# Normalisation and the gate chain of a hybrid layer placed inside the input projection

### What is the reference?

```python
h = rms_norm(x, norm_gain) * (1.0 + sc_a) + sh_a
aq, ak, av, ao, ag, bq, bk, bv, cq, ck, cv = split(h @ w_in + b_in)
qB, kB = rms_norm(bq, b_q_gain), rms_norm(bk, b_k_gain)     # groups of 64 columns
qC, kC = rms_norm(cq, c_q_gain), rms_norm(ck, c_k_gain)     # groups of 32 columns
qB, kB, qC, kC = (apply_axial_rope(a) for a in (qB, kB, qC, kC))   # latent tokens only
# mLSTM, one chunk:
b = cumsum(log_sigmoid(f))
dmat = where(tri, b[:, None] - b[None, :] + i[None, :], -inf)
m_row = maximum(b + m, dmat.max(-1))
m_new = maximum(b[-1] + m, (b[-1] - b + i).max(-1))
s = (q @ k.T) * exp(dmat - m_row[:, None])
```

### Which lines change?

The slices that hold the columns of the gates, B and C come first (IN_ORDER), those of the mLSTM's queries and keys last. Inside the loop over slices VectorE does, behind the move of a bank, a share of the gate chain or of the normalisation; TensorE multiplies the ten diagonals between the tiles; ScalarE does the logs, roots and exponentials between its splits of weights. The masked matrices (cm) take the place of X in SBUF, so X goes out to DRAM before the projection and comes back before the output projection. The barrier between projection and normalisation moves behind the normalisation; the transposes of queries and keys stand behind it.

```diff
+IN_ORDER = (2, 3, 4, 5, 6, 0, 1)
+DIAGS = {(2, 0): (0, 1), (2, 1): (2, 3), (2, 2): (4, 5), (2, 3): (6, 7), (3, 0): (8,), (3, 1): (9,)}
...
-        cm = HT.rearrange("p (d t h s) -> p d t h s", d=2, t=NT, h=4)
+        cm = AR[:, A_X:A_X + NT * D].rearrange("p (d t h s) -> p d t h s", d=2, t=NT, h=4)
...
# TensorE, in the loop over slices n and tiles t
                         V.close(ins)
+                        for u in DIAGS.get((n, t), ()):
+                            dg_t.next(pe)
+                            ps = V.open(pe)
+                            V.close(pe.matmul(ps[:, :].rearrange("p (h s) -> p h s", h=4), ones, dg[u % 2],
+                                              start=True, stop=True))
                     wi_read[-1].append(V.filled.n)
+                    if n == 1:
+
+                        lf_t.next(pe)
+                        ps = V.open(pe)
+                        pe.matmul(ps[:, 0:20], CON[:, C_TRIF:C_TRIF + P], lf[:, 0:20], start=True, stop=True)
+                        pe.matmul(ps[:, 20:40], CON[:, C_TRIB:C_TRIB + P], lf[:, 20:40], start=True, stop=True)
+                        V.close(pe.matmul(ps[:, 40:80], ones, lf[:, :], start=True, stop=True))
                 barrier()
...
# VectorE
+                def row_tops(u):
+                    seg, d, t = au[u]
+                    mask = CON[:, (C_MF, C_MB)[d]:(C_MF, C_MB)[d] + P]
+                    ps = V.take(v)
+                    tt(cm[:, d, t], ps[:, :].rearrange("p (h s) -> p h s", h=4),
+                       mask.unsqueeze(1).broadcast_to([P, 4, P]), ALU.add)
+                    V.give(v.tensor_reduce(topv[:, d, t, :], ps[:, :].rearrange("p (h s) -> p h s", h=4), AX_X, ALU.max))
+                    if u + 2 < len(au):
+                        diag(u + 2)
+                    v.drain()
+                    v.tensor_reduce(rowv[:, d, t, :], cm[:, d, t], AX_X, ALU.max)
...
                 for n in range(IN_SLICES):
+                    c0 = IN_ORDER[n] * IN_W
                     for t in range(NT):
                         ps = V.take(v)
-                        V.give(tt(PR[:, t, n * IN_W:(n + 1) * IN_W], ps[:, 0:IN_W],
-                                  ROWS[:, R_BIN + n * IN_W:R_BIN + (n + 1) * IN_W], ALU.add))
+                        V.give(tt(PR[:, t, c0:c0 + IN_W], ps[:, 0:IN_W], ROWS[:, R_BIN + c0:R_BIN + c0 + IN_W], ALU.add))
...
                             tt(WIL[i][:, :, :], WIR[i], WIH[i][:, :, :].bitcast(F32), ALU.subtract).then_inc(wi_split, 1)
-                barrier()
...
+                        for u in DIAGS.get((n, t), ()):
+                            row_tops(u)
+                        if (n, t) == (1, 0):
+                            v.drain()
+                            forget_signs()
+                        if (n, t) == (1, 3):
+                            log_forget()
+                        if (n, t) == (1, NT - 1):
+                            input_gates()
+                        if (n, t) == (3, 3):
+                            scan()
+                        if n == 3:
+                            b_squares(t)
+                            if t == NT - 1:
+                                v.drain().then_inc(group_squares, 1)
+                        if n == 4:
+                            if t == 0:
+                                reciprocals(0, 10)
+                            scaled(t, BQ, 0, 10, R_GB)
+                            if t in (1, 2):
+                                roped(t, BQ, B_GROUPS, 16, C_RB, btmp)
+                        if n == 5:
+                            c_squares(t)
+                            if t < 2:
+                                roped(t + 3, BQ, B_GROUPS, 16, C_RB, btmp)
...
+                        if n == 6:
+                            if t == 0:
+                                reciprocals(10, 26)
+                            scaled(t, CQ, 10, 26, R_GC)
+                            if t > 0:
+                                roped(t, CQ, C_GROUPS, 8, C_RC, ctmp)
+                            v.drain().then_inc(qk_ready, 1)
...
+                barrier()
...
# VectorE, before the output projection's results are added to X
+                v.wait_ge(x_home, 16 * (layer + 1))
...
# ScalarE, in the loop over slices, behind the high part of slice n
+                    if n == 2:
+
+                        sg_t.next(a)
+                        a.activation(lft[:, :], lft[:, :], ACT.Exp)
+                        a.drain()
+                        a.activation(lft[:, :], lft[:, :], ACT.Ln, bias=ones[:, 0:1]).then_inc(softplus_ready, 1)
+                    if n == 5:
+
+                        gs_t.next(a)
+                        a.activation(groot[:, :, 0:10], gss[:, :, 0:10], ACT.Sqrt, bias=eps, scale=1.0 / 64)\
+                            .then_inc(group_roots, 1)
+                        ma_t.next(a)
+                        a.activation(args[:, 0:160], args[:, 0:160], ACT.Exp).then_inc(ml_exps, 1)
+                        for u in range(len(au)):
+                            key_weights(u)
...
# transfers
+                if layer == 0:
+                    sp.wait_ge(setup_in, 16 * 3)
+                sp.dma_start(io["x"], X).then_inc(x_spilled, 16)
...
-                    sp.dma_start(WIR[n % 2].rearrange("p k n -> p (k n)"), io["w_in"][layer, n]).then_inc(wi_in[n % 2], 16)
+                    sp.dma_start(WIR[n % 2].rearrange("p k n -> p (k n)"), io["w_in"][layer, IN_ORDER[n]]).then_inc(wi_in[n % 2], 16)
...
                     load(io["w_out"][layer, n], KD * 512)
+                sp.dma_start(X, io["x"]).then_inc(x_home, 16)
```

More of the change, by code:

```diff
@@ L282, in hybrid_step @@
         H0 = 768
-        SQ = AR[:, W0:W0 + 1152]
+        bsq = PR[:, 3:5, 368:688]
+        csq = PR[:, 3:5, 368:624]
+        btmp = [PR[:, i, 368:688] for i in range(4)]
+        ctmp = [AR[:, A_WR + KD * IN_W + i * 256:A_WR + KD * IN_W + (i + 1) * 256] for i in range(4)]
         hsq = HT[:, H0:H0 + 512]
@@ L294, in hybrid_step @@
         q0 = A_WR
-        dg, pm, pt = (AR[:, q0 + i * 1024:q0 + (i + 1) * 1024].rearrange("p (s h n) -> p s h n", s=2, h=4)
-                      for i in range(3))
+        pm, pt = (AR[:, q0 + i * 1024:q0 + (i + 1) * 1024].rearrange("p (s h n) -> p s h n", s=2, h=4)
+                  for i in range(1, 3))
+        dg = [PR[:, 0:4, i * P:(i + 1) * P] for i in range(2)]
         wk = AR[:, q0 + 3072:q0 + 3584].rearrange("p (s n) -> p s n", s=2)
@@ L412, in hybrid_step @@
         x_back = sem("x_back")
+        x_home = sem("x_home")
         half_ready = sem("half_ready")
@@ L570, in _ @@
                 S.landed(pe)
-                pe.wait_ge(caches_in, 96 * (layer + 1))
+                pe.wait_ge(caches_in, 80 * (layer + 1))
                 units = b_units()
@@ L690, in _ @@
                 barrier()
[L693 to L697, removed]
                 au = a_units()
[L699 to L703, removed]
                 def by_rows(u, n, rhs):
@@ L945, in _ @@
             for layer in range(DEPTH):
-                v.wait_ge(vectors_in, 48 * (layer + 1))
+                v.wait_ge(vectors_in, 64 * (layer + 1))
                 for n in range(ADA_SLICES):
@@ L962, in _, with dth @@
                 v.drain().then_inc(it_half, 1)
+                gview = PR[:, :, AG:AG + 16].rearrange("p t (d x h) -> p d x t h", d=2, x=2)
+                def dth(ap):
+                    return ap.rearrange("p (d t h) -> p d t h", d=2, t=NT)
+                bc, bl, cc = dth(bci[:, 0:40]), dth(bci[:, 40:80]), dth(ci[:, :])
+                au = a_units()
+                k5 = args[:, :].rearrange("p (k n) -> p k n", k=5)
+                m5 = mtmp[:, :].rearrange("p (k n) -> p k n", k=5)
+                top, row, before, upto, rowto = (m5[:, k] for k in range(5))
@@ new lines, in _, with forget_signs @@
+                topv, rowv, beforev, uptov = dth(top), dth(row), dth(before), dth(upto)
+                ar = [dth(k5[:, k]) for k in range(4)]
+                def forget_signs():
+                    for d in range(2):
+                        v.tensor_scalar(dth(lft[:, :])[:, d], gview[:, d, 1], -1.0, None, ALU.mult)
+                    v.drain()
+                    for d in range(2):
+                        tt(dth(lft[:, :])[:, d], dth(lft[:, :])[:, d], gview[:, d, 1], ALU.min)
+                    v.drain().then_inc(gates_signed, 1)
+                    for d in range(2):
+                        v.tensor_scalar(dth(lf[:, :])[:, d], gview[:, d, 1], 0.0, None, ALU.min)
+                    v.memset(mstate[:, 0], 0.0)
@@ new lines, in log_forget, with diag, input_gates @@
+                def log_forget():
+                    sp_t.next(v)
+                    v.drain()
+                    tt(lf[:, :], lf[:, :], lft[:, :], ALU.subtract)
+                    v.drain().then_inc(log_f_ready, 1)
+                def diag(u):
+                    seg, d, t = au[u]
+                    tt(dg[u % 2], ident.unsqueeze(1).broadcast_to([P, 4, P]),
```

(163 more changed lines are left out.)

### What did one profiled run look like?

One profiled execution on the slowest core, in us unless ns is written; L12 is line 12 of the kernel. 1 busy time (PEld: TensorE's weight loads), 2 busy tenths in 40 slices (PEclk: granted clock), 3 DMA queues, 4 the chain that ended last, 5 costly groups with the idle time before them and its releaser, 6 DMA issues.

```text
span 5125.9 us, 71348 instructions
## 1 busy us (share of the span) xinstructions
PE 4845.4 (95%) x27494; PEld 4208.9 (82%) x27494; DVE 2876.2 (56%) x7110; ACT 1603.8 (31%) x2520; POOL 1215.6 (24%) x772
## 2 busy tenths in 40 slices
PE   8968799999999999999999687999999999999998
PEld 2955569999999988888739465799999999888887
DVE  1367524884555337777622774258935552377776
ACT  1134122333444322222221341323334443222222
POOL 0000001332222257422100000023332223573221
PEclk8968699999999999999999587999999999999999
DMA  7100111333334479888651001123334344788885
GB/s 268 60 8 1 75 54 66 120 120 140 146 145 165 165 240 307 297 296 294 219 226 60 8 1 75 54 74 122 120 136 165 134 156 169 262 298 302 296 293 201
DMA packets 275009, 812.58 MB, mean 159 GB/s; under 512 B 32008, under 2 KB 100104, under 8 KB 265224
## 3 DMA queue, kind: packets, MB, share of 16 engines
q1 hardware_dynamic: 190604, 525.10, 29.1%
q0 software_dynamic: 45056, 134.38, 7.7%
q10 hardware_dynamic: 39168, 151.01, 7.6%
HBM read 650.47 MB, written 159.91 MB: 158 GB/s over the span
## 4 chain that ended last, share of the span: by engine, by line
PE 92%; DVE 4%; DVEq 2%; ACT 1%; DMA 1%; issue 1%; SPq 0%; POOL 0%; ACTq 0%
PE sbank L491 12%; PE sbank L489 12%; PE sbank L490 12%; PE sbank L875 5%; PE sbank L878 5%; PE sbank L881 5%; PE vbank L881 4%; PE vbank L875 4%; PE vbank L878 4%; PE sbank L856 4%; PE vbank L515 3%; PE vbank L777 3%; DVE AR L921 2%; PE vbank L555 2%; PE vbank L554 2%; PE vbank L556 2%
## 5 line engine op out<-in xcount | busy, mean ns | idle before, releaser
L1757 POOL TENSOR_TENSOR UL<-AR,UH 128x1024 fp32r<-128x1024 f32 x256 | 624.0, 2438 | 3091.0 <-ACT UH L1529 3091.0
L489 PE MATMUL sbank<-HTH,UH 128*128 128x320 f32 x4096 | 1273.4, 311 | 15.1 <-POOL UL L1757 15.1
L490 PE MATMUL sbank<-HTL,UH 128*128 128x320 f32 x4096 | 1267.6, 309 | 0.0
L491 PE MATMUL sbank<-HTH,UL 128*128 128x320 f32 x4096 | 1267.4, 309 | 0.0
L489 PEld LDWEIGHTS sbank<-HTH,UH 128*128 128x128 f32 x4096 | 771.0, 188 | 15.5 <-issue 15.5
L490 PEld LDWEIGHTS sbank<-HTL,UH 128*128 128x128 f32 x4096 | 771.0, 188 | 0.0
L491 PEld LDWEIGHTS sbank<-HTH,UL 128*128 128x128 f32 x4096 | 770.6, 188 | 0.0
L1432 DVE TENSOR_SCALAR AR<-CON,AR 128x128 f32<-128x128 f32 x1024 | 323.0, 315 | 569.2 <-PE sbank L856 568.9
L1539 ACT ACTIVATE AR<-sbank 128x320 f32<-128x320 f32 x512 | 224.3, 438 | 1161.5 <-PE sbank L491 1161.3
L1720 ACT ACTIVATE VH<-AR 128x1024 fp32r<-128x1024 f32 x256 | 271.1, 1060 | 962.4 <-PE vbank L881 961.6
L1751 POOL DMA_INDIRECT AR<-in_v,AR x256 | 341.1, 1332 | 668.5 <-DVE AR L1325 629.2
(11 more groups left out here) (226 smaller groups left out, 7271.3 us busy)
## 6 DMA issues: line engine op xcount, KB each, us to landing
AR<-in_u SPq DMA_DIRECT2D x256, 512.0 KB, 3.2
AR<-in_v SPq DMA_DIRECT2D x256, 512.0 KB, 4.7
hidden<-AR ACTq DMA_DIRECT2D x256, 320.0 KB, 2.2
gates<-AR ACTq DMA_DIRECT2D x16, 4096.0 KB, 12.4
AR<-gates SPq DMA_DIRECT2D x64, 1024.0 KB, 8.5
AR<-hidden SPq DMA_DIRECT2D x256, 256.0 KB, 6.8
AR<-in_w_ada SPq DMA_DIRECT2D x24, 2048.0 KB, 8.9
AR<-in_w_in SPq DMA_DIRECT2D x14, 1472.0 KB, 6.1
```

The source lines that it names most:

```text
L489: pe.matmul(ps, UH[:, b, k, :], HTH[:, k, cols], start=(k == 0), stop=False)
L490: pe.matmul(ps, UH[:, b, k, :], HTL[:, k, cols], start=False, stop=False)
L491: ins = pe.matmul(ps, UL[:, b, k, :], HTH[:, k, cols], start=False, stop=(k == KD - 1))
L1757: g.tensor_tensor(UL[:, b % 2, :, :], UR[b % 2], UH[:, b % 2, :, :].bitcast(F32), ALU.subtract)\
```

### How fast was the old version?

| what | value |
|---|---|
| median of three runs | 5111.53 us (5108.65 to 5111.7) |
| profiled execution, its own time | 5127.66 us |
| its span in the profile | 5125.9 us |
| TensorE busy (PE) | 4845.4 us, 95% |
| VectorE busy (DVE) | 2876.2 us, 56% |
| ScalarE busy (ACT) | 1603.8 us, 31% |
| granted TensorE clock, mean | 0.948 |

### Faster or slower?

Run time went down by 2.4%.

The changed kernel takes 4996.36 us (median of four runs, 4986.14 to 5001.93) against 5111.61 us before: a ratio of 0.9759 with a 95% interval of 0.9738 to 0.978, or 115.25 us less. The forecast was 4994 us.

The account below looks back on a forecast made before the run. VectorE was to set the pace from the projection's third slice on. Savings of 17 (first stretch), 35 (gate chain) and 7 us (clock) made 59 us a layer, 118 us in all, giving 4994 us, 80% range 4955 to 5045.

Parts of the forecast that it names:

- The term of the first stretch: Stretch behind the projection, 59.5 us a layer: moving its work into the projection saves 59.5 - 30 - 12 = 17 us.
- the pace setter from the third slice on: Projection: VectorE sets the pace for five slices, about 125 us instead of 96, some 30 us more a layer.
- 12 us of exposed transposes: Behind the closing barrier: transposes formerly hidden behind the normalisation stand exposed, about 12 us a layer.
- The gate chain's term: Gate chain: 35 of its 38 us a layer saved; copies and clearings of the values stay.
- The clock's term: Attention and mLSTM: without the two gaps they start at a higher clock, 7 us a layer allowed.
- The way to the slow side: Five projection slices: waits for VectorE drop TensorE to 1.2 GHz, costing 68 us a layer, near 5130 us; slower 0.03.

### Why was the prediction right, and which of its terms were off?

**The cause.** The kernel ended 115.25 us earlier because VectorE work that TensorE used to wait out (the normalisation with rotation, and the mLSTM's gate chain) now runs beside the input projection's matmuls, where VectorE had been idle most of the time: it was busy 33.05 of 120.4 us there before and is busy 107.88 of 135.3 us now, while TensorE waits only 4.6 us for it and the two stretches in which it used to wait, 58.7 and 41.0 us long, are down to 17.3 and 2.9 us. With only the normalisation moved the kernel took 5042.6 us, near the 5043 us worked out for it beforehand; with only the gate chain moved it took 5080.1 us, 17 us more than expected. In the traces the two stages that were changed, the way from the projection to the first score and the gate chain, give back 76.0 us over both layers with the normalisation alone and 48.9 us with the gate chain alone, together 124.9 us against 128.4 us for both moves at once. With nothing moved, but TensorE's waits filled with idle matmuls that held its clock at 0.94 to 0.96, it took 5106.2 us against 5111.0.

**The sum was right in total, not term by term, and that it came within 3 us is luck.** It forecast 59 us a layer: 17 from the stretch up to attention, 35 from the gate chain, 7 from the clock. The traces show, as means of both layers, 26.1, 38.0 and about -1 us (attention 2.6 longer, mLSTM to output projection 1.5 shorter): 63 us a layer. The medians give 115.25 / 2 = 57.6 us a layer. The traced execution of the kernel before took 5127.66 us, 16 us above the median, at a mean granted clock of 0.948, and had 146.4 us of attention in its second layer where the first had 131.5. Of fourteen later runs of this kernel, the nine between 5108 and 5113 us have a clock of 0.951 or 0.952 and the five between 5122 and 5137 us one of 0.946 to 0.949: the long ones are those in which the clock stays low longer. If the two changed stages save their 128.4 us in every execution, then at the medians the rest of the kernel became 13 us longer, 6.6 us a layer (an estimate from 128.4 - 115.25; no trace of a median run shows it). Two terms that were 9 and 3 us too small and one that was 8 to 14 us too large cancelled.

**The term of the first stretch was too small.** The forecast took VectorE as the pace setter from the third slice on, 125 us for five slices in place of 96, and then 12 us of exposed transposes: 59.5 - 30 - 12 = 17 us saved. Measured, the five slices take some 122 us to VectorE's end (from about 179 to 300.8 us), so the size was nearly right, but the reason was not. In the third slice, which gets eight of the ten row maxima and the most VectorE work, TensorE is the busier of the two (27.04 against 25.27 us), as it is in all the others:

```profile
179.40:208.00 28.60, 27.04 (x135) 22.56 (x135) 25.27 (x41) 2.67 (x1) 0.00 (x0) 1.00 0.15 53
```

Over slices two to seven TensorE itself is busy 130.7 of 135.3 us; 10.3 of them are the diagonals and sums of the gates, which the forecast did not price on TensorE at all. VectorE adds 4.6 us of waits and 6.75 us at the end. The transposes took 10.5 us, not 12. The rest of the error was a cut of the stages 4.6 us before the projection's end in the kernel before: its last five slices took 120.4 / 6 x 5 = 100 us, not 96. With these numbers the sum is 58.7 - 21.5 - 10.5 = 26.7 us; from the projection's first matmul to the first score it took 204.0 us and takes 177.5.

**The gate chain's term held.** 35 of 38 us were forecast, counted up to the end of VectorE's chain; up to the mLSTM's first transpose it went from 41.3 to 3.2 us. What is left is the copies of the values, as foreseen (five copies of 0.29 us and the clearings).

**The clock's term failed.** The forecast gave 7 us a layer to attention and mLSTM starting at a higher clock once the two gaps were gone, the stretches ahead of them in which TensorE mostly waited. The traces show about -1 us. In the second layer of after, these are attention's first 71.4 us, the rest of it, and the mLSTM's units:

```profile
2784.60:2856.00 71.40, 69.33 (x284) 46.97 (x284) 40.87 (x192) 32.74 (x107) 0.00 (x0) 0.53 0.00 1
2856.00:2936.80 80.80, 80.48 (x618) 62.68 (x618) 58.12 (x232) 51.22 (x130) 0.00 (x0) 0.99 0.01 1
2939.80:2995.00 55.20, 54.05 (x303) 47.83 (x304) 38.85 (x135) 5.97 (x10) 0.00 (x0) 0.59 0.01 3
```

The gap before the mLSTM is gone, the clock just before it was full (0.99), and its units still run at 0.59, against 0.62 in the same layer before. Attention starts near the lower of the two levels (0.53) behind a gap that is shorter than before. The forecast took what had stood ahead of these stages for the cause of their low clock. The kernel before with idle matmuls in its gaps shows the same in its first layer: 0.94 in the gap, 0.53 in the 29.6 us behind it. The Trainium skill's page "TensorE: Matmul & The Clock Gate", section "HAM oscillation — how this bites in real kernels", describes waits between bursts of matmuls that bring the array back to half rate, so that the next burst starts slow. The traces agree inside the gaps (0.57 unfilled, 0.94 filled); they don't bear it out as the cause of the slow units behind these gaps, which stays open.

**The way to the slow side did not come.** It was feared that waits for VectorE would drop TensorE to 1.2 GHz in five slices, which would have cost 68 us a layer. The granted clock of the projection's slices two to seven is 1.00 before and after, and TensorE's waits in them come to 4.6 us in all, none longer than 1.8 us. What kept them so short was not tested; the four PSUM banks between the two engines may have helped, and no wait for a bank shows.

### What carries over to other kernels?

Where one engine waits out another's work, look for a neighbouring stage in which the second engine is idle, and count three things: its idle time there, what the move adds to the engine that sets that stage's pace (here 10.3 us of diagonals and sums a layer, more than twice its waits), and what was hidden behind the moved work and now stands alone (here 10.5 us of transposes). A gain that is expected from a higher clock deserves its own experiment: idle matmuls in the gaps of the unchanged kernel cost a few lines and gave 4.7 us in all. And a wait that the profile calls "issue" is worth a look at what ended just before: here it was the low part of the weights, which VectorE, now with more work in its stream, ended only 0.1 us before TensorE went on (3.0 of the 4.6 us; the kernel before has no such wait).

### What did the runs show of the hardware that was not expected?

Idle matmuls held TensorE's granted clock high in a wait (0.94 in the kernel before), and the 29.6 us of the first layer behind it were still granted 0.53, although the profile calls TensorE busy for 28.73 of them.

Attention starts this way everywhere. In all twelve traced layers (six kernels with the same attention, two layers each) its first 30 us were granted 0.50 to 0.60, with TensorE busy 27.8 to 29.1 us, whether the wait ahead was 16.5 or 60 us long and whether it was granted 0.55 or 1.00. The two ends of this range are the kernel before with idle matmuls and the kernel with the gate chain alone moved, both in the second layer:

```profile
2871.50:2901.50 30.00, 27.82 (x124) 17.30 (x124) 21.35 (x113) 16.97 (x67) 0.00 (x0) 0.60 0.00 1
...
2858.90:2888.90 30.00, 28.99 (x119) 18.57 (x121) 20.92 (x112) 16.67 (x65) 0.00 (x0) 0.50 0.00 1
```

What differs is how long it goes on. By rows of 10 us each, the clock came back to 1.00 some 28 us after the first score in seven of the twelve layers, after 49 us in two, 61 in two and 73 in one; attention then took 131.2 to 131.8, 141, 146.5 and 152.0 us, so each further 10 us at the lower level cost about 4.6 us. The long ones fall on the first layer in one execution and on the second in others. One of them is the second layer of the kernel before:

```profile
2878.30:2938.00 59.70, 57.95 (x237) 38.76 (x239) 35.76 (x170) 28.53 (x95) 0.00 (x0) 0.52 0.00 1
```

Why attention's first units run at half clock, and what decides how long it stays there, was not found.
